# Attention value products as pairs of 64 key rows in two PSUM banks, with a fourth buffer of exponentials and the filling in lumps

**Profiler page.** The page is one execution under the profiler, slowest core; times in us unless marked ns, Lnnn a source line. Parts: engine busy times, 40 slices in busy tenths (PEclk is TensorE's granted clock), DMA queues, the critical chain, the costliest instruction groups (busy, mean ns, idle before and its releaser), DMA issues.

```text
span 2080.3 us, 44581 instructions; the slowest of 8 cores (2068.6 to 2080.3 us)
## 1 busy us (share of the span) xinstructions
PE 1971.3 (95%) x16301; PEld 1089.5 (52%) x16542; DVE 979.4 (47%) x1827; ACT 1175.1 (56%) x2250; POOL 217.2 (10%) x302
## 2 busy tenths in 40 slices
PE   4999999999999999997988999999999999999998
PEld 2666666655656566564554444444444444444444
DVE  3666565555555666646454533333332424232322
ACT  3777777778888889886887323323232323232322
POOL 3333323230111011100000000000000000000000
PEclk9999999999999999999999999999999999999999
DMA  8568655461555665521559723130404040313111
GB/s 290 172 156 166 168 138 148 128 131 57 97 103 111 118 125 93 103 63 61 134 128 165 150 58 92 38 105 16 127 16 117 11 122 21 101 41 86 51 43 42
DMA packets 188833, 212.72 MB, mean 102 GB/s; under 512 B 126096, under 2 KB 146896, under 8 KB 187856
## 3 DMA queue, kind: packets, MB, share of 16 engines
q1 hardware_dynamic: 146768, 174.19, 29.6%
q0 software_dynamic: 41856, 35.66, 13.0%
HBM read 164.39 MB, written 60.49 MB: 108 GB/s over the span
## 4 chain that ended last, share of the span: by engine, by line
PE 87%; DVE 4%; issue 3%; ACT 2%; DMA 2%; SPq 1%; DVEq 0%; ACTq 0%
PE ps L1010 22%; PE ps L997 22%; PE ps L984 11%; PE ps L806 10%; PE ps L1029 7%; PE ps L797 5%; PE ps L899 5%; DMA s_S32s<-sg 2%; ACT s_PT L1058 2%; PE ps L1034 1%; DVE s_accS L1507 1%; PE ps L933 1%; PE ps L910 1%; DMA s_x1r<-x1s 0%; PE ps L889 0%
## 5 line engine op out<-in xcount | busy, mean ns | idle before, releaser
L1058 ACT ACTIVATE s_PT<-ps,s_k_btab 128x1024 bf16<-128x1024 f32 (+1 forms) x544 | 568.4, 1085 | 102.5 <-PE ps L1029 81.1
L997 PE MATMUL ps<-s_fT,s_Wup 128*128 128x512 bf16 (+1 forms) x2262 | 452.6, 359 | 5.8 <-DVE s_accS L1507 1.5
L1010 PE MATMUL ps<-s_Wdn,s_upT 128*128 128x512 bf16 (+1 forms) x2072 | 455.2, 379 | 2.1
L984 PE MATMUL ps<-s_KV,s_PT 128*128 128x130 bf16 x4224 | 340.5, 224 | 24.1 <-DVE s_accS L1507 20.2
L997 PEld LDWEIGHTS ps<-s_fT,s_Wup 128*128 128x128 bf16 x2304 | 209.1, 98 | 246.6 <-issue 6.1
L1010 PEld LDWEIGHTS ps<-s_Wdn,s_upT 128*128 128x128 bf16 (+1 forms) x2112 | 207.3, 98 | 248.2
L1213 ACT ACTIVATE s_rst<-ps 128x512 f32<-128x512 f32 (+1 forms) x288 | 158.6, 555 | 283.8 <-PE ps L997 276.3
L984 PEld LDWEIGHTS ps<-s_KV,s_PT 128*128 128x128 bf16 x4224 | 250.9, 99 | 129.5 <-issue 123.9
L1567 DVE TENSOR_TENSOR s_upT<-s_rst 128x512 bf16<-128x512 f32 (+1 forms) x288 | 182.8, 640 | 245.5 <-ACT s_rst L1213 244.5
L806 PE MATMUL ps<-s_Win,s_hT 128*128 128x512 bf16 (+1 forms) x992 | 231.1, 380 | 7.2 <-POOL s_Win L1624 1.6
L1227 ACT ACTIVATE s_rst<-ps 128x512 f32<-128x512 f32 (+1 forms) x66 | 39.4, 597 | 330.0 <-PE ps L1010 330.0
(11 more groups left out here) (167 smaller groups left out, 1701.8 us busy)
## 6 DMA issues: line engine op xcount, KB each, us to landing
s_xin<-xp SPq DMA_DIRECT2D x32, 512.0 KB, 4.7
s_x1r<-x1s SPq DMA_DIRECT2D x32, 512.0 KB, 5.3
s_xres<-x1s SPq DMA_DIRECT2D x32, 512.0 KB, 5.3
yp<-s_yf SPq DMA_DIRECT2D x32, 512.0 KB, 2.9
s_wst<-win SPq DMA_DIRECT2D x5, 2048.0 KB, 26.3
s_xre<-xp SPq DMA_DIRECT2D x19, 512.0 KB, 4.2
x1s<-s_xre SPq DMA_DIRECT2D x19, 512.0 KB, 4.0
kp<-s_kf SPq DMA_DIRECT2D x32, 256.0 KB, 5.6
```

The costliest lines, as they stand in the source:

```text
L984: ins = pe.matmul(bank[6 + qt][:, s * VW:(s + 1) * VW], lhsT=pt[:, s, q0:q0 + 128], rhs=Vat(h, 2 * m + t), start=m == 0 and t == 0 and s == 0,
L997: ins = pe.matmul(bank[b][:, 0:ntk], lhsT=Wup[:, kc, c_ * 128:(c_ + 1) * 128], rhs=fT[gp % 2][:, kc, 0:ntk], start=kc == 0, stop=kc == 7, ...
L1010: ins = pe.matmul(bank[b][0:nt, :], lhsT=upT[:, c_, kk * 128:kk * 128 + nt], rhs=Wdn[c_ // 8][:, c_ % 8, n * 512:(n + 1) * 512], start=c_ ...
L1058: act.activation(out=PT[n % NPT][:, :, 0:w], in_=ps[:, 2 + 2 * sl:4 + 2 * sl, 0:w], func=AF.Exp, bias=C["btab"][:, bi:bi + 1], scale=0.125 ...
```

**Timings so far.**

| | before |
|---|---|
| median of 3 runs | 2076.99 us |
| profiled execution, its own time | 2081.83 us |
| its span (slowest of 8 cores) | 2080.3 us |
| TensorE busy | 1971.3 us (95%) |
| ScalarE busy | 1175.1 us (56%) |
| VectorE busy | 979.4 us (47%) |
| values, 4224 matmuls, busy | 340.5 us |
| scores, 2176 matmuls, busy | 213.5 us |
| exponentials, 544, busy | 568.4 us |

**Computes.**

```python
s1 = jnp.einsum('bqhd,bkhd->bhqk', q[..., :DIFF_DH], k[..., :DIFF_DH]) * scale    # DIFF_DH = 64
s2 = jnp.einsum('bqhd,bkhd->bhqk', q[..., DIFF_DH:], k[..., DIFF_DH:]) * scale
mask = (k_pos[None, :] // CHUNK) <= (q_pos[:, None] // CHUNK)                     # CHUNK = 64
dist = jnp.abs(q_pos[:, None] - k_pos[None, :]).astype(jnp.float32)
bias = jnp.where(mask[None], -slopes[:, None, None] * dist[None], -jnp.inf)
p = jax.nn.softmax(s1 + bias, axis=-1) - lam * jax.nn.softmax(s2 + bias, axis=-1)
return jnp.einsum('bhqk,bkhv->bqhv', p, v.astype(jnp.float32))
```

**Change tried.** The values of steps with 0 < m < g (all but the first and the last key pair of each head, 420 of the 544 steps) are computed by `half_values`: each matmul takes 64 of the 128 key rows, and two neighbours take different row halves and write different banks. One call does eight such matmuls, which give each of the two banks one half of the key rows; the second call, with the banks swapped, gives the rest and stands behind the scores of the next step. The exponentials get a fourth buffer, which lies over the scratch that the first normalizations of the MLP's input used, so these use another. Filling is put in the timeline at most every second step, or where a head begins or ends.

```diff
-NPT = 3
+NPT = 4
+def row_steps(steps):
+    n_all = len(steps)
+    return [0 < m < g and n + 3 < n_all for n, (gi, h, m, g) in enumerate(steps)]
+
+def row_maps(rows):
+    out = []
+    for n, r in enumerate(rows):
+        out.append(1 - out[n - 1] if n and rows[n - 1] else 0)
+    return out
...
-            while done < target - 1e-6 and n >= hold:
+            while done < target - 1e-6 and n >= hold and (gap or m == g or lump == n or n - lump >= 2):
+                lump = n
...
-    PT = [at("PT%d" % i, [128, 2, 512]) for i in range(NPT)]
+    PT = [at("PT%d" % i, [128, 2, 512]) for i in range(3)]
...
     rst = [at("rst%d" % i, [128, 512], F32) for i in range(2)]
+    PT.append(at("PT3", [128, 2, 512], where=cur[0] - 2048))
...
                 if n + 2 < NP_:
                     pe.wait_ge(S["exp"], n + 1)
                     scores(pe, n + 2)
+                if n >= 1 and in_rows[n - 1]:
+                    pe.wait_ge(S["pva"], sum(in_rows[:n]))
+                    half_values(pe, n - 1, 1 - row_map[n - 1]).then_inc(S["pv"], 1)
+            elif kind == "PV" and in_rows[o]:
+                pe.wait_ge(S["exp"], o + 1)
+                half_values(pe, o, row_map[o]).then_inc(S["pva"], 1)
...
+    def half_values(pe, n, mp):
+        gi, h, m, g = steps[n]
+        pt = PT[n % NPT]
+        for t in range(2):
+            for s in range(2):
+                for half in range(2):
+                    qt = half ^ mp
+                    q0 = t * 256 + qt * 128
+                    k0 = 64 * half
+                    ins = pe.matmul(bank[6 + qt][:, s * VW:(s + 1) * VW], lhsT=pt[k0:k0 + 64, s, q0:q0 + 128],
+                                    rhs=Vat(h, 2 * m + t)[k0:k0 + 64, :], start=False, stop=False, skip_group_check=True)
+        return ins
...
                 if i == 0:
                     act.wait_ge(S["adone"], 1)
+                if i == 1:
+                    act.wait_ge(S["sc"], group_last[NG - 2] + 1)
+                if i in (2, 3):
+                    act.wait_ge(S["ftd%d" % (i % 2)], 16)
...
-                junk = fxn[:, :] if i >= 4 else rst[1][:, :].bitcast(BF16)
+                junk = fxn if i >= 4 else fx(i)
```

More of the change, by code:

```diff
@@ L322, in timeline @@
     hold = 0
+    lump = -2
     cur = []
@@ L451 @@
     + ["wbn", "wag", "wsum", "wln", "wr", "wy", "xr0", "xr1", "x1st0", "x1st1"]
-    + ["sc", "exp", "pv", "accev", "ep", "epm", "epl", "epr", "eoc"]
+    + ["sc", "exp", "pv", "pva", "accev", "ep", "epm", "epl", "epr", "eoc"]
     + ["prep", "aprep", "pprep", "vone", "ht0", "ht1", "kd0", "kd1"]
@@ L688, in build_program @@
     NP_ = len(steps)
+    in_rows = row_steps(steps)
+    row_map = row_maps(in_rows)
     group_first = {}
```

**Predicted.** TensorE's order of work was taken as the bound, with ScalarE close behind. Saving 44 us of row changes and giving back 14 left net 30 us: 2047 us, range 2022 to 2085.

**Effect.** New time over old: 1.0079, so slower.

The changed kernel takes 2093.77 us, the kernel before 2078.16 us beside it: ratio 1.0079, 95% interval 1.0059 to 1.0098. It is slower by 0.8%, about 16 us, where 30 us less were forecast. All times from here on are medians of the runs at the usual granted clock, so that one of the four runs here (2333.57 us, granted clock 0.85 to 0.90 on all cores) is left out.

A forecast was written before the change was run, and what follows sets the result against it.

The forecast's parts named there:

- Pairs run together: In the value matmuls: two 64-row halves in different banks run at once, so eight pairs cost the same 0.46 us.
- serial weight loads: Value matmuls, strongest opposing case: a pair takes 0.11 us instead of 0.058, about 2200 us; slower had chance 0.18.
- A change between 64 and 128 rows costs 0.10 us: On TensorE: each switch between 64-row and 128-row matmuls costs 0.10 to 0.11 us, twice per step before the change.
- 44 us saved: On TensorE's path: 420 steps each save 0.105 us, row changes falling from 0.21 to 0.11 us per step.
- A third given back, 14 us: In the attention steps: lumps, waiting for the first half and uneven steps return about a third of the saving, 14 us.
- the wait for the first half: Between a step's two value halves: one part of the 14 us given back, with no size of its own.
- ScalarE close behind: ScalarE's exponentials: 1.075 us each plus some 5% other work need about 1.13 of the new 1.14 us step.
- lumps: Filling put in every second step: row changes fall to 0.11 us per step; also part of the 14 us given back.

**Why the prediction of a gain was wrong.**

**The main cause.** The paired form saved TensorE 37 us and brought 53 us of new waits, and the largest share of these, 22 us, came because TensorE outran its own instruction fetch: the paired form doubles the instructions of a value product. A block of 256 recorded instructions lasted 7.4 us instead of 10.2, and at about 20 of 92 block ends TensorE stood, mostly for 0.2 to 2.4 us. A block ran 2.2 us or more after its fetch had started, and the fetch started a median 3 us after the block before had begun, one in twenty 6 to 7 us after, so that the late ones needed 8 to 9 us in all. The profile shows such a stop as idle time before a matmul that "issue" ended: 13.5 us in front of the paired value matmuls; before the change it was 2.8 us in front of the values between 500 and 1050 us. This term was put at nothing in the forecast, which counted TensorE's time in columns and row changes and never in instructions.

When half of the value products were left out of both forms (and half of most exponentials), so that the same pairs came with fewer instructions, a block lasted 9.5 us and the stops were nearly gone. The paired form was then 5 us slower (2010.2 against 2005.0 us, a distance that the runs cannot tell from none); with the value products whole and the same short exponentials it had been 13 us slower (2082.2 against 2069.6). So the stops are the largest cause, not the only one.

**Pairs run together: right.** By their start times a pair takes about 0.057 us, so eight pairs take the 0.46 us of eight full matmuls. The feared serial weight loads, with 2200 us, did not come.

**A change between 64 and 128 rows costs 0.10 us: right.** Scores to values fell from a usual 0.202 to 0.106 us and values to scores from 0.152 to 0.053. By the Trainium skill, TensorEngine Tiling (Array Packing), section Key Properties, a change of the tiling mode drains the engine; the trace agrees, with about 0.1 us each.

**44 us saved: somewhat too much.** Split at its matmuls, TensorE's attention work without waits fell from 656.0 to 619.1 us on average, 37 us, for 376 row changes fewer (1,091 before, 715 after). The forecast let only the filling change the form, one change fewer in each of 420 steps. But the first and last key pairs of each head kept 128 rows, and the way from their masks into paired values went from 0.056 to 0.152 us and out of these into the next full values from about 0.057 to 0.147, 53 and 56 times.

**A third given back, 14 us: right in kind, half the size.** The forecast named the wait for the first half, ScalarE close behind, and lumps. Waits for exponentials rose by 15 us and waits for the first half of the same values by 14. The second comes from the place of the second half behind the scores: without filling between, it has to wait 0.1 us for the first. Lumps as such were not the trouble: without them the changed form took 2096.3 us, with them 2093.8. ScalarE's pace was a part of it and not the loss: with half of most exponentials left out the changed form was still 13 us slower.

**What came of the sum.** 37 saved, 22 lost to instruction fetches, 15 to exponentials, 14 to first halves, and about 2 to smaller waits: 16 us slower, as measured. Of the 47 us between forecast and time, the missing fetch term makes 22, the give-back 15 and the saving 7. These waits don't simply add: with the stops nearly gone, by leaving out half of the value products, waits for exponentials grew by 17 us and there was still no gain. With the pairs in two of the four heads alone, most stops went and the kernel was still 0.4% slower (2086.2 us), and the lumps alone, without pairs, cost 0.5% (2088.9 us, scattered). No run removed the wait for the first half, so whether the form can gain without it is open. So is what makes a fetch start early or late.

**What to carry to other kernels.**

Before splitting matmuls into smaller ones that "cost the same", count instructions per microsecond: this kernel streamed almost without stops at a block of 256 in 10 us, had some at 8.5 and lost about 3% of the stage's time at 7.4. If an operation is split in two halves and the second waits for the first, see what stands between them: the 0.27 us over the scores did not cover the 0.37 us until the first half was through. Look for idle time that only "issue" ended inside a run of like matmuls, and for the same distance in instructions between such places. And count a saving per switch at every border of the new form, not only the one that was meant to be kept.

**What the runs showed of the hardware that was not expected.**

- A block of instructions was ready 2.3 to 2.5 us after its fetch began, though its 16 KB packet took about 1 us. The fetch began a median 3 us after the block before had started, whether that block lasted 7.4 or 10.2 us.
- The second of two matmul groups, held by a semaphore that the first sets at its end, started 0.37 us after the first group's last matmul where nothing else held it (over 150 times on core 1), though a matmul of the kind follows another after 0.057 us.
- Two waits on semaphores that were long satisfied, set ahead of each of eight value matmuls, raised the eight from 0.46 to 1.27 us, 0.10 us for each pair of waits, and the kernel from 2078.5 to 2482.2 us, while the granted clock in its attention stage was 0.87 instead of 0.97.
- Less work brought less than its time: leaving out half of the value matmuls (96 us of TensorE by count) took 65 us off the kernel before (2069.6 to 2005.0), while all TensorE waits in its attention stage grew from 45 to 71 us on average.
